# Masked products of a two-direction chunked scan: one pair of engines or one

### What does this kernel compute?

```python
def ssd_chunked(xdt, adt, bm, cm):            # chunks of 128 positions, 8 heads, 2 groups
    a_cs = jnp.cumsum(a, axis=-1)
    decay_in = jnp.exp(segsum(a))             # masked to one side
    cb = jnp.einsum('bclgn,bcsgn->bgcls', cq, bq)
    y_diag = jnp.einsum('bgcls,bgrcls,bcsgrp->bclgrp', cb, decay_in, x)
    ...
    y_off = jnp.einsum('bclgn,bcgrpn,bgrcl->bclgrp', cq, prev, jnp.exp(a_cs))
    return y_diag + y_off
y = y_f + y_b + skip                          # forward and backward direction
gated = y * silu(z)                           # then a grouped norm, cast to bf16
```

### Which lines change?

`pool_w` goes. VectorE masks C·B of both groups with one instruction for each triangle (128x256), forms `xdt` of both directions with one (128x1024), and `Wm` of both directions with one for each group (128x1024). `y1 + y2` moves from GpSimd to VectorE, behind the addition of the diagonal part. GpSimd keeps `Yb`, one product a chunk, and the sum for the rotary part in four chunks. Waits follow: one signal `wm` for `wmf` and `wmb`, one signal `xd` for `xdf` and `xdb`.

```diff
     def dve_w(ci):
         ...
-        for g in range(2):
-            dve.tensor_tensor(out=cbm[:, g, 0, :], in0=pb[2][:, g * 128:(g + 1) * 128], in1=c.TU, op=ALU.mult).then_inc(cbm_ok.s, 1)
-            dve.tensor_tensor(out=cbm[:, g, 1, :], in0=pb[2][:, g * 128:(g + 1) * 128], in1=c.TL, op=ALU.mult).then_inc(cbm_ok.s, 1)
-        dve.wait_ge(cbm_ok.s, cbm_ok.at(4 * ci + 3))
+        for d, mask in enumerate((c.TU, c.TL)):
+            dve.tensor_tensor(out=cbm[:, :, d, :], in0=pb[2][:, 0:256].rearrange("p (g l) -> p g l", l=128), in1=mask.unsqueeze(1).to_broadcast([128, 2, 128]),
+                              op=ALU.mult).then_inc(cbm_ok.s, 1)
         if ci >= 2:
             dve.wait_ge(yd_mm.s, yd_mm.at(ci - 2))
+        dve.tensor_tensor(out=xdt[:].rearrange("p d (h q) -> p d h q", q=64), in0=x3(x_tok[:, ci, :]).unsqueeze(1).to_broadcast([128, 2, 8, 64]),
+                          in1=dtw[:, :, ci, :].unsqueeze(3).to_broadcast([128, 2, 8, 64]), op=ALU.mult).then_inc(xd.s, 1)
+        dve.wait_ge(cbm_ok.s, cbm_ok.at(2 * ci + 1))
         for g in range(2):
-            dve.tensor_tensor(out=Wm[:, 0, g * 4:(g + 1) * 4, :], in0=Eb[:, g * 4:(g + 1) * 4, :], in1=cbm[:, g, 0, :].unsqueeze(1).to_broadcast([128, 4, 128]),
-                              op=ALU.mult)._wait_ge(eb_ok.s, eb_ok.at(2 * ci + g)).then_inc(wmf.s, 1)
-        dve.tensor_tensor(out=x3(xdt[:, 0, :]), in0=x3(x_tok[:, ci, :]), in1=bc3(dtw[:, 0, ci, :], 8, 64), op=ALU.mult).then_inc(xdf.s, 1)
+            dve.wait_ge(eb_ok.s, eb_ok.at(2 * ci + g))
+            dve.tensor_tensor(out=Wm[:, :, g * 4:(g + 1) * 4, :], in0=Eb[:, g * 4:(g + 1) * 4, :].unsqueeze(1).to_broadcast([128, 2, 4, 128]),
+                              in1=cbm[:, g, :, :].unsqueeze(2).to_broadcast([128, 2, 4, 128]), op=ALU.mult).then_inc(wm.s, 1)
     def dve_y(ci):
         ...
-        dve.wait_ge(yd_mm.s, yd_mm.at(ci))
-        dve.tensor_tensor(out=y1[:], in0=y1[:], in1=pb[3][:, :], op=ALU.add)._wait_ge(ysum.s, ysum.at(ci)).then_inc(st.s, 1); c.nd += 1
-        dve.wait_ge(st.s, c.nd)
+        dve.wait_ge(y1_ok.s, y1_ok.at(ci))
+        dve.tensor_tensor(out=y1[:], in0=y1[:], in1=pb[3][:, :], op=ALU.add)._wait_ge(yd_mm.s, yd_mm.at(ci)).then_inc(st.s, 1); c.nd += 1
+        dve.wait_ge(y2_ok.s, y2_ok.at(ci))
+        dve.tensor_tensor(out=y1[:], in0=y1[:], in1=y2[:], op=ALU.add)._wait_ge(st.s, c.nd).then_inc(ysum.s, 1)
+        dve.wait_ge(ysum.s, ysum.at(ci))
         dve.tensor_tensor(out=y1[:], in0=y1[:], in1=szs[ci % 2][:], op=ALU.mult)._wait_ge(p_ev.s, p_ev.at(pev_n[("z", ci)])).then_inc(y_g.s, 1)
-    def pool_w(ci):
-        ...
-        pool.wait_ge(cbm_ok.s, cbm_ok.at(4 * ci + 3))
-        for g in range(2):
-            pool.tensor_tensor(out=Wm[:, 1, g * 4:(g + 1) * 4, :], in0=Eb[:, g * 4:(g + 1) * 4, :], in1=cbm[:, g, 1, :].unsqueeze(1).to_broadcast([128, 4, 128]),
-                               op=ALU.mult)._wait_ge(eb_ok.s, eb_ok.at(2 * ci + g)).then_inc(wmb.s, 1)
-        pool.tensor_tensor(out=x3(xdt[:, 1, :]), in0=x3(x_tok[:, ci, :]), in1=bc3(dtw[:, 1, ci, :], 8, 64), op=ALU.mult).then_inc(xdb.s, 1)
     def pool_prog():
         ...
-        pool_yb(0); pool_w(0)
+        pool_yb(0)
         pool_yb(1)
         for ci in range(16):
             if ci + 2 < 16:
                 pool_yb(ci + 2)
-            if ci + 1 < 16:
-                pool_w(ci + 1)
-            pool.wait_ge(y1_ok.s, y1_ok.at(ci))
-            pool.tensor_tensor(out=y1[:], in0=y1[:], in1=y2[:], op=ALU.add)._wait_ge(y2_ok.s, y2_ok.at(ci)).then_inc(ysum.s, 1)
             for e in fsteps[ci]:
                 pool_ent(e)
```

More of the change, by code:

```diff
@@ L906, in ssd @@
     yf_ok = sig("yf_ok"); yb_ok = sig("yb_ok"); seg_mm = sig("seg_mm"); eb_ok = sig("eb_ok"); cb_mm = sig("cb_mm"); cbm_ok = sig("cbm_ok")
-    wmf = sig("wmf_ok"); wmb = sig("wmb_ok"); xdf = sig("xdf_ok"); xdb = sig("xdb_ok"); yd_mm = sig("yd_mm"); yo_mm = sig("yo_mm")
+    wm = sig("wm_ok"); xd = sig("xd_ok"); yd_mm = sig("yd_mm"); yo_mm = sig("yo_mm")
     y1_ok = sig("y1_ok"); y2_ok = sig("y2_ok"); ysum = sig("ysum"); y_g = sig("y_gated"); gsq = sig("gsq"); gms = sig("gms"); gln = sig("gln"); grs = sig("grs")
@@ L1143, in pe_cb @@
         if ci > 0:
-            pe.wait_ge(cbm_ok.s, cbm_ok.at(4 * ci - 1))
+            pe.wait_ge(cbm_ok.s, cbm_ok.at(2 * ci - 1))
         for g in range(2):
@@ L1151, in pe_out @@
         Wm = Wms[ci % 2]; xdt = xdts[ci % 2]
[L1152 to L1155, removed]
+        pe.wait_ge(wm.s, wm.at(2 * ci + 1))
+        pe.wait_ge(xd.s, xd.at(ci))
         if ci > 0:
@@ L1200, in pe_prog @@
                 pe_ent(e)
-        pe.wait_ge(cbm_ok.s, cbm_ok.at(63))
+        pe.wait_ge(cbm_ok.s, cbm_ok.at(31))
         for g in range(2):
@@ L1219, in act_exp @@
         if hg == 0 and ci > 0:
-            act.wait_ge(wmf.s, wmf.at(2 * ci - 1))
-            act.wait_ge(wmb.s, wmb.at(2 * ci - 1))
+            act.wait_ge(wm.s, wm.at(2 * ci - 1))
         act.activation(out=Eb[:, hg * 4:(hg + 1) * 4, :], in_=pb[0][:, :].rearrange("p (h l) -> p h l", l=128), func=AF.Exp)._wait_ge(
@@ L1284, in dve_w @@
         if ci > 0:
-            dve.wait_ge(wmf.s, wmf.at(2 * ci - 1))
-            dve.wait_ge(wmb.s, wmb.at(2 * ci - 1))
+            dve.wait_ge(wm.s, wm.at(2 * ci - 1))
         dve.wait_ge(cb_mm.s, cb_mm.at(ci))
-        for g in range(2):
-            dve.tensor_tensor(out=cbm[:, g, 0, :], in0=pb[2][:, g * 128:(g + 1) * 128], in1=c.TU, op=ALU.mult).then_inc(cbm_ok.s, 1)
-            dve.tensor_tensor(out=cbm[:, g, 1, :], in0=pb[2][:, g * 128:(g + 1) * 128], in1=c.TL, op=ALU.mult).then_inc(cbm_ok.s, 1)
-        dve.wait_ge(cbm_ok.s, cbm_ok.at(4 * ci + 3))
+        for d, mask in enumerate((c.TU, c.TL)):
+            dve.tensor_tensor(out=cbm[:, :, d, :], in0=pb[2][:, 0:256].rearrange("p (g l) -> p g l", l=128), in1=mask.unsqueeze(1).to_broadcast([128, 2, 128]),
+                              op=ALU.mult).then_inc(cbm_ok.s, 1)
         if ci >= 2:
             dve.wait_ge(yd_mm.s, yd_mm.at(ci - 2))
+        dve.tensor_tensor(out=xdt[:].rearrange("p d (h q) -> p d h q", q=64), in0=x3(x_tok[:, ci, :]).unsqueeze(1).to_broadcast([128, 2, 8, 64]),
+                          in1=dtw[:, :, ci, :].unsqueeze(3).to_broadcast([128, 2, 8, 64]), op=ALU.mult).then_inc(xd.s, 1)
+        dve.wait_ge(cbm_ok.s, cbm_ok.at(2 * ci + 1))
         for g in range(2):
-            dve.tensor_tensor(out=Wm[:, 0, g * 4:(g + 1) * 4, :], in0=Eb[:, g * 4:(g + 1) * 4, :], in1=cbm[:, g, 0, :].unsqueeze(1).to_broadcast([128, 4, 128]),
-                              op=ALU.mult)._wait_ge(eb_ok.s, eb_ok.at(2 * ci + g)).then_inc(wmf.s, 1)
-        dve.tensor_tensor(out=x3(xdt[:, 0, :]), in0=x3(x_tok[:, ci, :]), in1=bc3(dtw[:, 0, ci, :], 8, 64), op=ALU.mult).then_inc(xdf.s, 1)
+            dve.wait_ge(eb_ok.s, eb_ok.at(2 * ci + g))
+            dve.tensor_tensor(out=Wm[:, :, g * 4:(g + 1) * 4, :], in0=Eb[:, g * 4:(g + 1) * 4, :].unsqueeze(1).to_broadcast([128, 2, 4, 128]),
+                              in1=cbm[:, g, :, :].unsqueeze(2).to_broadcast([128, 2, 4, 128]), op=ALU.mult).then_inc(wm.s, 1)
     def dve_y(ci):
@@ L1378, in pool_yb @@
         pool.tensor_tensor(out=Yb[:], in0=c.TL.unsqueeze(1).to_broadcast([128, 8, 128]), in1=bc3(aaw[:, 1, ci, :], 8, 128), op=ALU.mult).then_inc(yb_ok.s, 1)
-    def pool_w(ci):
-        Wm = Wms[ci % 2]; xdt = xdts[ci % 2]
-        if ci >= 2:
-            pool.wait_ge(yd_mm.s, yd_mm.at(ci - 2))
-        pool.wait_ge(cbm_ok.s, cbm_ok.at(4 * ci + 3))
-        for g in range(2):
-            pool.tensor_tensor(out=Wm[:, 1, g * 4:(g + 1) * 4, :], in0=Eb[:, g * 4:(g + 1) * 4, :], in1=cbm[:, g, 1, :].unsqueeze(1).to_broadcast([128, 4, 128]),
-                               op=ALU.mult)._wait_ge(eb_ok.s, eb_ok.at(2 * ci + g)).then_inc(wmb.s, 1)
-        pool.tensor_tensor(out=x3(xdt[:, 1, :]), in0=x3(x_tok[:, ci, :]), in1=bc3(dtw[:, 1, ci, :], 8, 64), op=ALU.mult).then_inc(xdb.s, 1)
     def pool_prog():
@@ L1411, in ssd @@
     c.old = old + [s.close(n) for s, n in ((p_mm, len(order)), (p_ev, len(pev_n)), (rcos, 8), (rsin, 8), (roped, 8), (xw_ok, 31), (st_mm, 31), (st_h, 31), (hbb_ok, 16),
-                                           (hfb_ok, 17), (hf_z, 1), (dm_ok, 8), (yf_ok, 16), (yb_ok, 16), (seg_mm, 32), (eb_ok, 32), (cb_mm, 16), (cbm_ok, 64), (wmf, 32), (wmb, 32),
-                                           (xdf, 16), (xdb, 16), (yd_mm, 16), (yo_mm, 33), (y1_ok, 16), (y2_ok, 16), (ysum, 16), (y_g, 17), (gsq, 34), (gms, 17), (gln, 17), (grs, 17),
+                                           (hfb_ok, 17), (hf_z, 1), (dm_ok, 8), (yf_ok, 16), (yb_ok, 16), (seg_mm, 32), (eb_ok, 32), (cb_mm, 16), (cbm_ok, 32), (wm, 32),
+                                           (xd, 16), (yd_mm, 16), (yo_mm, 33), (y1_ok, 16), (y2_ok, 16), (ysum, 16), (y_g, 17), (gsq, 34), (gms, 17), (gln, 17), (grs, 17),
                                            (stok_ok, 34), (stok_tr, 17), (ssm_ev, 17), (ssz, 1), (h_ex, 1), (dw_ok, 2), (qh_ok, 2))]
```

### What did one profiled run look like?

One profiled execution on the slowest core, in us unless ns is written; L12 is line 12 of the kernel. 1 busy time (PEld: TensorE's weight loads), 2 busy tenths in 40 slices (PEclk: granted clock), 3 DMA queues, 4 the chain that ended last, 5 costly groups with the idle time before them and its releaser, 6 DMA issues.

```text
span 2011.6 us, 27410 instructions; the slowest of 8 cores (2002.6 to 2011.6 us)
## 1 busy us (share of the span) xinstructions
PE 1728.7 (86%) x10099; PEld 763.8 (38%) x10099; DVE 947.3 (47%) x1251; ACT 1055.9 (52%) x1457; POOL 289.5 (14%) x275
## 2 busy tenths in 40 slices
PE   5998998866666359999999999979879999699997
PEld 2665554333333112233222222225544444244443
DVE  2243577457777502543454444555635543244422
ACT  1445676334444458886888888842334431244421
POOL 0100110044444200000000000000023312222212
PEclk8999999987888779998999999979989999899999
DMA  9864170220000090000100100106379953576612
GB/s 275 160 188 109 19 93 26 90 47 19 8 19 22 6 267 24 22 22 23 43 22 22 43 22 26 59 8 223 126 95 111 111 62 114 89 69 64 63 58 90
DMA packets 182048, 148.79 MB, mean 74 GB/s; under 512 B 112417, under 2 KB 160161, under 8 KB 181922
## 3 DMA queue, kind: packets, MB, share of 16 engines
q0 software_dynamic: 120912, 49.31, 19.8%
q1 hardware_dynamic: 58930, 95.64, 15.3%
q10 hardware_dynamic: 2080, 2.10, 0.4%
HBM read 160.14 MB, written 27.79 MB: 93 GB/s over the span
## 4 chain that ended last, share of the span: by engine, by line
PE 75%; DVE 7%; ACT 5%; DMA 5%; issue 4%; POOL 2%; SPq 1%; DVEq 0%; ACTq 0%; POOLq 0%
PE ps L1555 13%; PE ps L1931 8%; PE ps L1950 8%; PE ps L1529 8%; PE ps L1939 7%; PE ps L151 4%; PE ps L1561 4%; PE ps L440 4%; PE ps L1742 3%; PE ps L993 3%; PE ps L418 1%; DMA vA<-vs 1%; PE ps L402 1%; PE ps L1138 1%; DMA qhs<-qhst 1%
## 5 line engine op out<-in xcount | busy, mean ns | idle before, releaser
L1612 ACT ACTIVATE PT<-ps 128x1024 bf16<-128x1024 f32 x512 | 501.4, 1021 | 120.8 <-PE ps L1529 102.2
L1555 PE MATMUL ps<-PT,vA 128*128 128x512 bf16 x1024 | 315.6, 388 | 11.6 <-DMA vA<-vs 5.8
L1529 PE MATMUL ps<-qT,kT 64*128 64x512 bf16 x1024 | 202.0, 392 | 21.1 <-DMA kT<-kTs 20.3
L1931 PE MATMUL ps<-h2T,wgb 128*128 128x512 bf16 (+1 forms) x1232 | 180.2, 292 | 40.7 <-DMA wgb<-w_ffn_in 27.5
L1898 POOL DMA_DIRECT2D wgb<-w_ffn_in x44 | 38.9, 884 | 1011.1 <-DVEq L65 766.9
L1950 PE MATMUL ps<-wfob,actT 128*128 128x512 bf16 x704 | 156.8, 387 | 7.0 <-DVE actT L1992 7.0
L1939 PE MATMUL ps<-h2T,wub 128*128 128x512 bf16 x704 | 159.0, 379 | 0.0
L1931 PEld LDWEIGHTS ps<-h2T,wgb 128*128 128x128 bf16 x1232 | 91.6, 98 | 140.0 <-issue 50.5
L1529 PEld LDWEIGHTS ps<-qT,kT 64*128 64x128 bf16 x1024 | 49.2, 93 | 202.3 <-issue 202.0
L1984 DVE SCALAR_TENSOR_TENSOR facc<-fraw,pc,facc 128x1024 f32<-128x1024 f32 x44 | 56.5, 1285 | 143.1 <-ACT facc L1967 143.1
L1555 PEld LDWEIGHTS ps<-PT,vA 128*128 128x128 bf16 x1024 | 59.5, 97 | 133.3 <-issue 133.3
(11 more groups left out here) (337 smaller groups left out, 2656.9 us busy)
## 6 DMA issues: line engine op xcount, KB each, us to landing
xt<-x SPq DMA_DIRECT2D x48, 512.0 KB, 5.9
wab<-w_ada SPq DMA_DIRECT2D x22, 1024.0 KB, 16.9
wgb<-w_ffn_in POOLq DMA_DIRECT2D x44, 256.0 KB, 5.0
wub<-w_ffn_in POOLq DMA_DIRECT2D x44, 256.0 KB, 5.7
x1s<-x1t SPq DMA_DIRECT2D x16, 512.0 KB, 5.7
xr<-x1s SPq DMA_DIRECT2D x16, 512.0 KB, 3.2
out<-ot POOLq DMA_DIRECT2D x16, 512.0 KB, 3.0
wfob<-w_ffn_out POOLq DMA_DIRECT2D x22, 256.0 KB, 6.3
```

The costliest lines, as they stand in the source:

```text
L1529: ins = pe.matmul(pb[2 * (n % 2) + sub][:, :], lhsT=kT[prt, h, kt * 128:(kt + 1) * 128], rhs=qT[prt, h, qg * 512:(qg + 1) * 512], start=Tr ...
L1555: pe.matmul(bank(sub, u)[:, :], lhsT=vA[:, kt, h * 128:(h + 1) * 128], rhs=PT[i % NPT][:, sub * 512:(sub + 1) * 512], start=kt == 0, stop= ...
L1612: act.activation(out=PT[i % NPT][:], in_=ps[:, b:b + 1024], func=AF.Exp, scale=0.125)._wait_ge(sc_ok.s, sc_ok.at(n)).then_inc(pt_ok.s, 1)
L1931: ins = pe.matmul(pb[k % 2][:, 0:r1 - r0], lhsT=wgb[wj][:, kc, :], rhs=h2T[:, kc, t0 - 1 + r0:t0 - 1 + r1], start=kc == 0, stop=kc == 7)
```

### What were the times without the change?

| | |
|---|---|
| time, median of 3 | 2020.04 us |
| the profiled execution's own time | 2013.2 us |
| its span (slowest of 8 cores; they lie at 2002.6 to 2011.6) | 2011.6 us |
| mean granted TensorE clock | 0.929 |
| busy over the span: PE, VectorE, ScalarE, GpSimd | 86%, 47%, 52%, 14% |
| stretch 427 to 690 us, 263 us (the chunks of the scan), busy: PE, VectorE, ScalarE, GpSimd | 172.68, 194.01, 117.05, 109.98 us |
| granted TensorE clock in that stretch | 0.82 |

### What did the forecast say?

VectorE's loop was taken as the bound where ScalarE waited for its gated product, TensorE's chain elsewhere. 13 us in the chunks and some 3 at the start made 16 less: 2004 us, range 1993 to 2013.

### Did it help?

The kernel now needs 0.69% less time.

The changed kernel takes 2005.94 us (median of 4 runs, 2005.21 to 2008.32), the kernel before 2020.09 us beside it; the ratio is 0.9931, with a 95% interval of 0.9914 to 0.9948. That is 14 us less, where 16 were forecast. In some executions, of every kernel, the cores of one half of the chip, or of both, show a lower TensorE clock and the time is some per cent longer; ratios and means here leave those out.

What follows compares the result with a forecast made beforehand.

Steps and rivals of the forecast that it cites:

- The products are slow because GpSimd runs beside them: Forward `Wm` pair in each scan chunk: most of its 2.69 us is waiting on GpSimd; a lone product took 0.42.
- The prices of the wide instructions: VectorE's chunk, first mask to last product: masks 0.7 us, `xdt` 1.2, two `Wm` 1.6; 3.5 in all, 1.7 less.
- The rival: Four-dimensional products stay at 1.35 us per 128x512; loop grows 1.4 us a chunk, near 2042 us; slower by over 0.2%: 0.04.
- The wait for GpSimd's sum replaced by a 0.7 us addition: VectorE's 1.37 us wait in a chunk becomes an addition of about 0.7 us, 0.7 less.
- About 38 us less on VectorE, of which 13 arrive in the chunks: VectorE's loop 2.4 us shorter in 16 chunks; counted only ScalarE's 13.1 us wait for the gated product, in 8 chunks.
- That order on ScalarE sets the cap: In the chunks, ScalarE's squares follow its second exponential, which hangs on TensorE's z, q and exponents; 13 us arrive, not 38.
- The start of the stage, 3 us: At the scan's beginning, `Yb` of chunk 1, freed of GpSimd's two products and `xdt`, starts some 3 us earlier.
- `Yb` still collides with whatever VectorE does beside it: In the scan chunks, GpSimd's `Yb` meets VectorE's work as before; no size given.
- The stages behind only shift: Stages after the scan move earlier without further gain or loss; no size given.

### Why was the prediction right?

The main cause of the measured outcome, 14 us less: VectorE and GpSimd held each other up on the masked products. Once GpSimd's products were gone, VectorE did both directions in 3.1 us a chunk where it had needed 5.2 for one, and the sum of the two directions, 0.7 us on VectorE, replaced a wait of 1.4. Of the 40 us that VectorE so gained 30 came back as waits for TensorE and ScalarE. The mechanism was right; that the total came within 2 us is in part luck, as the fourth point says.

- **The products are slow because GpSimd runs beside them: held.** The prediction took this from a single row, a 128x512 product that began 0.04 us ahead of GpSimd's and took 0.42 us instead of the usual 1.35 to 1.37; in the pair that it set against this, GpSimd had begun first, by 0.02 us. GpSimd's rows, in both places:

```profile
411.34 1.39 POOL L1386 TENSOR_TENSOR Wm<-Eb,cbm 128x512 bf16<-128x512 bf16 x1 [5.91 <-ACT Eb L1222]
...
549.11 2.44 POOL L1386 TENSOR_TENSOR Wm<-Eb,cbm 128x512 bf16<-128x512 bf16 x2 [6.22 <-DVE cbm L1290]
```

With all products on VectorE but in the old narrow form, the same instruction took 0.42 us (median of 64); with the sum alone moved and GpSimd's products left in place, it stayed at 1.37. The Trainium skill, page "SBUF — State Buffer", section "SBUF: two separate sides", says that a VectorE operation with two inputs in SBUF and a GpSimd operation that reads SBUF contend for a shared pair of ports, that whoever starts first has it for the whole instruction, and that the other is blocked. The traces agree: 0.42 alone, 1.37 beside GpSimd.
- **The prices of the wide instructions: held.** 3.5 us were forecast from the first mask to the last product of a chunk, 3.1 were measured, with 0.68 us (median) for a `Wm` product of both directions (128x1024) where 0.8 was put in, and 1.2 for `xdt` where 1.2 was. The rival, that four-dimensional products run no faster than 1.35 us for 128x512 even alone, fell with this.
- **The wait for GpSimd's sum replaced by a 0.7 us addition: held.** 22.0 us of waiting in 16 chunks became 11.1 us of work. With the sum moved alone the scan got 5.2 us shorter, with the products alone 9.5, with both 14.2.
- **About 38 us less on VectorE, of which 13 arrive in the chunks: held in where, in part luck in how much.** VectorE's products, masks and sum fell by 29.5 + 10.9 = 40.4 us. Of that 12.7 came back as longer waits for ScalarE's squares, which stand in its program behind an exponential that waits for TensorE, and 17.5 as waits for TensorE's results and the copies of them (rotary 4.8 and 5.0, state 6.7, output 1.0); the prediction named the squares and TensorE's chain, not the state and rotary products. It said that the gain comes only in the 8 chunks in which ScalarE had waited for the gated product, whose squares it takes. That is what came: on the slowest core these got 11.2 us shorter, the other seven 0.8. But it took the whole 13.1 us of that waiting as gain, and only 7.7 of it went; 5.4 us stayed, in 5 chunks. The difference was made up elsewhere: one of the eight chunks alone gained 4.1 us, more than the 2.4 that VectorE's shorter program was priced at. In it TensorE's granted clock also rose from 0.84 to 0.90, and a product of VectorE that had met GpSimd's `Yb` before (2.38 us) ran without it after.
- **That order on ScalarE sets the cap: supported, not settled.** With the squares moved ahead in both kernels, the change shortened the scan by 22.1 us in place of 14.2, but TensorE's clock differed (0.78 without the change, 0.82 with it), and a wait of 14 us for the copied state came in with that order in both.
- **The start of the stage, 3 us: held.** The first exponent product of the second chunk came 15.0 us after that of the first before and 12.5 us after, 2.5 less. It was no longer `Yb`, GpSimd's product for the backward exponents, that it waited for: `Wm` on VectorE met that product and took 1.85 us, and TensorE then waited 4.0 us for `Yf`, VectorE's product for the forward exponents.
- **`Yb` still collides with whatever VectorE does beside it: held.** The product of the state with its decay took 2.38 us beside it and 0.68 alone, before and after the change.
- **The stages behind only shift: held.** The scan is 14.2 us shorter and the kernel 14.
- **Width of the instructions:** the prediction gave it no share, and splitting every wide instruction of VectorE's products in two lengthened the scan by only 1.0 us, with one trace of each kernel.

### What carries over to other kernels?

Before work is shared between VectorE and GpSimd, look for one row in which the same product ran alone: if it is a third of the usual duration (0.42 us against 1.35 here), the second engine costs the first more than it takes off it, and its round trips come on top. Then bound the gain not by what the busiest engine saves but by the idle time that its successor spends waiting for it; here that was 13 us of 38, and it named the chunks in which the gain came. It isn't exact: only 7.7 us of that waiting went, and the chunks got 12.0 us shorter. To compare variants that differ by less than the run-to-run change of the whole kernel, measure the stage on all cores of the profile, look at the clock in it, and average the spans of all cores over all runs as a check.

### What did the runs show of the hardware?

- Who starts first often pays less, and for longer than one instruction, but the start alone doesn't decide. In the kernel before, the two engines began 0.02 us apart, GpSimd first, and VectorE's pair took 2.69 us. With three products a chunk put on GpSimd in the changed kernel, GpSimd began 0.29 us behind VectorE in 14 of 15 chunks. In 12 of them three VectorE products in a row ran at their own pace (1.22 us, then 1.28 for two), and GpSimd's three took 5.4 to 5.8 us in place of some 3.5: three times the 1.15 us that one of them took while VectorE read PSUM. In the two others VectorE's pair took 3.2 us. What makes the difference is open.
- VectorE's products that read PSUM weren't slowed by GpSimd: they kept 0.68 us beside GpSimd's product of the load, while the sum, with both inputs in SBUF, took 1.57 us beside GpSimd's work (another core of the kernel with the load, timeline):

```profile
544.70 1.15 POOL L1386 TENSOR_TENSOR blst<-x_tok 128x512 bf16<-128x512 bf16 x1
544.73 0.68 DVE L1304 TENSOR_TENSOR y<-ps,EC 128x512 f32<-128x512 f32 x1
...
545.81 1.26 POOL L1065 TENSOR_TENSOR krst<-rt,rt 128x512 bf16<-128x512 f32 x1
546.04 1.57 DVE L1308 TENSOR_TENSOR y<-y,y 128x512 f32<-128x512 f32 x1
```

- A 128x1024 product of VectorE with both inputs in bf16 (`Wm`) took 0.68 us; with one or both in f32 it took 1.21 to 1.22 us (`xdt`, whose factor `dtw` is f32, and `Yf`). The Trainium skill, page "VectorE: DVE Perf Modes", section "The perf-mode tier table (the rule you actually need)", has tensor_tensor at twice the rate for bf16 in SBUF; the rows agree, 0.68 against 1.22.
